# Pooling box sums cut to the columns and rows that are read, and two row copies moved earlier

### Which function is being tuned?

```python
POOL_WINDOWS = (2, 4, 8, 16)

def window_bounds(pos, w, length):
    lo = w // 2
    hi = w - 1 - lo
    return jnp.clip(pos - lo, 0, length), jnp.clip(pos + hi + 1, 0, length)

def pool_grid(xp, rows):
    ...
    for gi, w in enumerate(POOL_WINDOWS):
        r0, r1 = window_bounds(r, w, rows)
        c0, c1 = window_bounds(col, w, GRID_W)
        s = sat[:, :, :, gi]
        s_r1, s_r0 = s[:, r1], s[:, r0]
        tot = s_r1[:, :, c1] - s_r0[:, :, c1] - s_r1[:, :, c0] + s_r0[:, :, c0]
        cnt = ((r1 - r0)[:, None] * (c1 - c0)[None, :]).astype(jnp.float32)
        outs.append(tot / cnt[None, :, :, None])
    mean = jnp.stack(outs, axis=3)
    return (mean - xf).reshape(b_, n, POOL_GROUPS, POOL_GC)
```

### What does the change do?

For each window the column sums start from the token grid itself (first add of neighbours straight from it, with the edge columns copied), zeros are written only where they are read, and every add covers only the columns or rows that the result reads. The widest window (16 tokens a side on a grid of 8 rows) covers all rows for every token, so its row sums become one tree over the 8 rows (4, 2, 1) and a broadcast. The copy `row(5)` moves from behind the fourth gate scan to behind the second, and `row(7)` from behind four feature products to behind two.

```diff
--- before.py
+++ after.py
@@ -164,7 +164,7 @@
 ADA_HOME = (0, 1, 2, 3) + (0,) * 8
 ADA_TURN = (1, 1, 1, 1) + tuple(range(2, 10))
 NO_ROW = 4 * T * 4
-POOL_STEPS = sum(5 + 2 * (q + 1) for q in range(4))
+POOL_STEPS = sum((1 + q) + min(q + 1, 3) + 2 for q in range(4))
 
 
 def phase_first(nc, k, a, moe, ex):
@@ -900,23 +900,44 @@
             def windows(q):
                 half = 1 << q
                 x = poolT[:, q, :].rearrange("p (r c) -> p r c", c=64)
+                count = inv[q].rearrange("p (r c) -> p r c", c=64)
+                lo = 8 - half
+                mid = rows_[0][:, 8:16, :]
                 dve.wait_ge(ev_v, q + 1)
-                dve.memset(cols[0], 0.0)
-                boxed(dve.memset(rows_[0], 0.0))
-                boxed(dve.tensor_copy(cols[0][:, :, 8:72], x))
+                if q < 3:
+                    dve.memset(rows_[0][:, lo:8, :], 0.0)
+                    if q:
+                        dve.memset(rows_[0][:, 16:15 + half, :], 0.0)
+                if q == 0:
+                    dve.tensor_copy(mid[:, :, 0:1], x[:, :, 0:1])
+                    boxed(dve.tensor_tensor(mid[:, :, 1:64], x[:, :, 0:63], x[:, :, 1:64], ALU.add))
+                else:
+                    if half > 2:
+                        dve.memset(cols[0][:, :, 72:70 + half], 0.0)
+                    dve.memset(cols[0][:, :, lo:7], 0.0)
+                    dve.tensor_copy(cols[0][:, :, 7:8], x[:, :, 0:1])
+                    dve.tensor_copy(cols[0][:, :, 71:72], x[:, :, 63:64])
+                    boxed(dve.tensor_tensor(cols[0][:, :, 8:71], x[:, :, 0:63], x[:, :, 1:64], ALU.add))
                 src = 0
-                for s in range(q + 1):
-                    n = 80 - (2 << s) + 1
-                    boxed(dve.tensor_tensor(cols[1 - src][:, :, 0:n], cols[src][:, :, 0:n], cols[src][:, :, (1 << s):(1 << s) + n], ALU.add))
+                for s in range(1, q + 1):
+                    n = 64 + 2 * half - (2 << s)
+                    dst = mid if s == q else cols[1 - src][:, :, lo:lo + n]
+                    boxed(dve.tensor_tensor(dst, cols[src][:, :, lo:lo + n], cols[src][:, :, lo + (1 << s):lo + (1 << s) + n], ALU.add))
                     src = 1 - src
-                boxed(dve.tensor_copy(rows_[0][:, 8:16, :], cols[src][:, :, 8 - half:72 - half]))
-                src = 0
-                for s in range(q + 1):
-                    n = 24 - (2 << s) + 1
-                    boxed(dve.tensor_tensor(rows_[1 - src][:, 0:n, :], rows_[src][:, 0:n, :], rows_[src][:, (1 << s):(1 << s) + n, :], ALU.add))
-                    src = 1 - src
-                box = rows_[src][:, 8 - half:16 - half, :]
-                boxed(dve.tensor_tensor(box, box, inv[q].rearrange("p (r c) -> p r c", c=64), ALU.mult))
+                if q < 3:
+                    src = 0
+                    for s in range(q + 1):
+                        n = 8 + 2 * half - (2 << s)
+                        boxed(dve.tensor_tensor(rows_[1 - src][:, lo:lo + n, :], rows_[src][:, lo:lo + n, :], rows_[src][:, lo + (1 << s):lo + (1 << s) + n, :], ALU.add))
+                        src = 1 - src
+                    box = rows_[src][:, lo:lo + 8, :]
+                    boxed(dve.tensor_tensor(box, box, count, ALU.mult))
+                else:
+                    box, part = mid, rows_[1]
+                    boxed(dve.tensor_tensor(part[:, 0:4, :], mid[:, 0:4, :], mid[:, 4:8, :], ALU.add))
+                    boxed(dve.tensor_tensor(part[:, 4:6, :], part[:, 0:2, :], part[:, 2:4, :], ALU.add))
+                    boxed(dve.tensor_tensor(part[:, 6:7, :], part[:, 4:5, :], part[:, 5:6, :], ALU.add))
+                    boxed(dve.tensor_tensor(box, part[:, 6:7, :].to_broadcast([P, 8, 64]), count, ALU.mult))
                 boxed(dve.tensor_tensor(x, box, x, ALU.subtract))
 
             def advance(step):
@@ -1029,10 +1050,11 @@
             dve.wait_ge(scan_ready, 1)
             dve.wait_ge(z_v, 1)
             for i in range(4):
+                if i == 2:
+                    row(5)
                 link(dve.scalar_tensor_tensor(out=cum[:, i, :], in0=cum[:, i, :], scalar=0.0, in1=el[:, i, :], op0=ALU.min, op1=ALU.subtract))
                 back = slice(None) if i < 2 else slice(None, None, -1)
                 dve.tensor_tensor_scan(cum[:, i, back], scanmask, cum[:, i, back], 0.0, ALU.mult, ALU.add).then_inc(cum_done, 1)
-            row(5)
             dve.wait_ge(cum_done, 4)
             for i in range(4):
                 lastp = 63 if i < 2 else 0
@@ -1051,10 +1073,10 @@
             for d in range(2):
                 dd = slice(2 * d, 2 * d + 2)
                 dve.tensor_tensor(el[:, dd, :], el[:, dd, :], kT[:], ALU.mult).then_inc(feat, 1)
+            row(7)
             for d in range(2):
                 dd = slice(2 * d, 2 * d + 2)
                 dve.tensor_tensor(ei[:, dd, :], ei[:, dd, :], kT[:, :, 0:T], ALU.mult).then_inc(feat, 1)
-            row(7)
             col(7)
             dve.wait_ge(ev_a, 6)
             for d in range(2):
```

### What does the profiler show before the change?

One profiled execution on the slowest core, in us unless ns is written; L12 is line 12 of the kernel. 1 busy time (PEld: TensorE's weight loads), 2 busy tenths in 40 slices (PEclk: granted clock), 3 DMA queues, 4 the chain that ended last, 5 costly groups with the idle time before them and its releaser, 6 DMA issues. The chain is left out here.

```text
span 2129.3 us, 42403 instructions
## 1 busy us (share of the span) xinstructions
PE 1973.0 (93%) x17831; PEld 1051.8 (49%) x17831; DVE 938.8 (44%) x1809; ACT 378.7 (18%) x628; POOL 298.5 (14%) x389
## 2 busy tenths in 40 slices
PE   6999978998899999999899986999989999999998
PEld 4545543443243443434243433546576568884443
DVE  3933453332233332323232335385465465546564
ACT  3410331111011111111111113323133210000000
POOL 1000002221222222222122221002220000000000
PEclk9999988999999999999899998999997999999999
DMA  9623868999999999999999998500101402224441
GB/s 355 220 81 134 302 235 350 411 412 424 425 424 424 424 424 424 424 425 423 425 422 424 418 423 313 176 0 1 54 13 41 169 21 99 79 80 164 162 178 59
DMA packets 123717, 557.01 MB, mean 262 GB/s; under 512 B 16114, under 2 KB 19286, under 8 KB 74322
## 3 DMA queue, kind: packets, MB, share of 16 engines
q1 hardware_dynamic: 114032, 536.21, 62.7%
q0 software_dynamic: 8256, 16.83, 2.1%
q10 hardware_dynamic: 1282, 1.75, 0.3%
HBM read 542.53 MB, written 16.92 MB: 263 GB/s over the span
## 5 line engine op out<-in xcount | busy, mean ns | idle before, releaser
L1441 PE MATMUL ps<-W,x_modulated 128*32 128x512 f32 x2640 | 322.7, 613 | 38.1 <-DMA W<-in_w_gu 27.3
L1573 DVE TENSOR_SCALAR gate<-ps 128x256 f32<-128x256 f32 x77 | 32.7, 424 | 561.7 <-PE ps L1445 561.7
L1441 PEld LDWEIGHTS ps<-W,x_modulated 128*32 128x32 f32 x2640 | 91.5, 111 | 222.0 <-issue 159.7
L1441 PE MATMUL ps<-W_high,x_modulated 128*32 128x512 f32 x1376 | 172.9, 609 | 13.9 <-DMA W_high<-in_w_gu 11.4
L1533 ACT ACTIVATE sig<-gate 128x256 f32<-128x256 f32 x81 | 33.8, 417 | 828.2 <-DVE gate L1573 789.9
L1457 PE MATMUL ps<-W,hidden_turned 128*32 128x256 f32 x2736 | 164.3, 383 | 0.0
L2010 PE MATMUL ps<-turned_rows,W 128*128 128x512 f32 (+1 forms) x336 | 139.7, 574 | 1.7 <-PEq L132 1.3
L1457 PEld LDWEIGHTS ps<-W,hidden_turned 128*32 128x32 f32 x2736 | 102.0, 112 | 62.1 <-issue 19.7
L3059 PE MATMUL ps<-turned_rows,W 128*128 128x256 f32 x512 | 116.4, 380 | 2.4 <-PE ps L3059 2.2
L1371 POOL DMA_INDIRECT x_rows<-moe_xn,rows_idx x81 | 108.0, 1333 | 69.1 <-POOL rows_idx L1377 68.2
L3217 PE MATMUL ps<-W,mix_room 128*128 128x512 f32 x256 | 115.2, 593 | 1.7 <-PEq L2365 1.5
(11 more groups left out here) (609 smaller groups left out, 2812.0 us busy)
## 6 DMA issues: line engine op xcount, KB each, us to landing
W<-in_w_gu SPq DMA_DIRECT2D x139, 1024.0 KB, 26.9
W<-in_w_down SPq DMA_DIRECT2D x71, 1024.0 KB, 27.5
W_high<-in_w_gu SPq DMA_DIRECT2D x69, 1024.0 KB, 26.4
W_high<-in_w_down SPq DMA_DIRECT2D x35, 1024.0 KB, 26.3
W<-in_mlp_w SPq DMA_DIRECT2D x32, 1024.0 KB, 6.5
W<-in_w_ada SPq DMA_DIRECT2D x12, 2048.0 KB, 9.0
turned_rows<-in_w_gu SPq DMA_DIRECT2D x24, 1024.0 KB, 25.9
h<-in_w_gu SPq DMA_DIRECT2D x24, 1024.0 KB, 27.1
```

Of the source, the lines that this page charges most:

```text
L1441: last = pe.matmul(gu_out(j), xs[:, kk, :], quarter(ex.view(n), j), start=kk == 0, stop=False)
L1573: dve.tensor_scalar(gate[:], gu_bank[:, 0:256], SWIGLU_LIMIT, None, ALU.min).then_inc(gated, 1)
```

### How fast was the old version?

| what | value |
|---|---|
| device time, median of 3 (lowest, highest) | 2130.93 us (2129.55, 2131.53) |
| the profiled execution's own time | 2131.14 us |
| its span in the trace | 2129.3 us |
| TensorE busy | 1973.0 us, 93% |
| VectorE busy | 938.8 us, 44% |
| ScalarE busy | 378.7 us, 18% |
| mean granted TensorE clock | 0.964 of full speed |

### Faster or slower?

The kernel needs nearly the same time, 0.25% less.

| | before | changed |
|---|---|---|
| device time, median (lowest, highest), 20 runs each | 2132.78 us (2128.21, 2136.56) | 2127.47 us (2123.82, 2131.08) |
| profiled execution: its own time, span | 2131.14 us, 2129.3 us | 2126.3 us, 2124.5 us |
| VectorE busy | 938.8 us | 919.4 us |
| TensorE busy | 1973.0 us | 1972.8 us |
| mean granted TensorE clock | 0.964 | 0.964 |

The ratio is 0.9975 with a 95% interval of 0.9969 to 0.9982: 5.3 us faster, between 3.8 and 6.6 us. VectorE lost 19.4 us of work.

The account below looks back on a forecast made before the run. The prediction took TensorE to set the pace from 49 to 120 us; its four waits, 0.60 + 0.25 + 0.89 + 2.74 = 4.48 us, would go and the gain reach the end: 2126.5 us, between 2124.8 and 2129.4 us.

Parts of the forecast that it names:

- What bounds the stretch: From 49 to 120 us: TensorE sets the pace at full granted clock, so it can gain no more than its four waits.
- What VectorE saves: VectorE's four windows: about 7 us saved in the widest, 4 to 5 us in each smaller, roughly 20 us in all.
- That each wait would end: TensorE's four waits: first windows end earlier, scans 4 to 5 us earlier, seventh copy near 110 us, wanted at 115.
- The size of the sum: TensorE's four waits up to 120 us: 0.60 + 0.25 + 0.89 + 2.74 = 4.48 us gained.
- That the gain reaches the end: Experts' stage, saturated by DMA: first loads are released by TensorE's progress, so it starts 4.5 us earlier and keeps the gain.
- The way to the slower side: Second block's stretch: mean granted clock 0.92 instead of 0.94, costing 9.2 us, time 2135.7 us; chance of slower 0.04.

### Why was the prediction right?

The prediction was 2126.5 us, between 2124.8 and 2129.4 us, as 4.4 us less than the 2130.93 us then measured for the kernel before; measured over 20 runs each were 2127.47 and 2132.78 us, 5.3 us less. That the time itself came within 1.0 us is in part luck: the kernel before measured 1.85 us more over 20 runs than over the 3 that were known, the gain was 0.9 us larger than forecast, and the two in part cancel. A gain of over 0.2% had a chance of 0.55; it was 0.25%, with an interval of 0.18 to 0.31%. Step by step:

**What bounds the stretch.** The prediction held that TensorE sets the pace from 49 to 120 us, and that the change can win only TensorE's four waits there, 0.60, 0.25, 0.89 and 2.74 us, whatever work leaves VectorE. These were waits for VectorE to read a pool projection out of PSUM (0.60), for its copies of the fifth and the seventh piece of the modulation vector, which TensorE transposes (0.25 and 2.74), and for a key eviction by ScalarE that hangs on VectorE's gate scans (0.89). That they ended is the main cause of the measured outcome, and it is shown: the trace of the changed kernel has none of the four waits, and the distance from TensorE's first gate product to the transpose of the seventh modulation piece fell from 63.79 to 58.59 us, by 5.20 us. With every box sum left out it was still 58.59 us. So of VectorE's time only what ended these waits counts: its busy time fell by 19.4 us for the 5.20 us, and another 17 us left out gave nothing.

**What VectorE saves.** Forecast: about 7 us in the widest window, 4 to 5 us in each smaller one, about 20 us in all. Measured: the widest went from 13.3 to 5.7 us (7.6), the smaller ones from 7.2 to 2.9, 9.6 to 4.8 and 11.7 to 7.0 us (4.3, 4.8, 4.7). The Trainium skill (VectorE: DVE Perf Modes, "The TRN2 errata — SBUF-src ops pay a fixed extra latency per instruction") gives a float32 `tensor_tensor` of N elements (N + 151) / 0.96 ns. The traces agree: 0.69 us for 512 elements and 1.69 us for the old add of 1472. So an add cut from 1472 to 512 elements won 1.00 us, while the shortest add of the new tree, 64 elements, still took 0.23 us.

**That each wait would end.** Forecast: the seventh copy near 110 us, where its transpose wants it at 115. Measured: the copy at 110.08 us, the transpose at 115.13 us. Forecast for the scans: an end 4 to 5 us earlier. Measured: the last one ended 33.5 us after TensorE's first gate product in place of 37.9 us, 4.3 us earlier, enough for both waits in the middle. More was not to be had there, since VectorE, once it had less to do, waited 3.00 us for ScalarE ahead of the scans. With the two copies back in their old places and the new box sums, no wait returned (58.59 us again, ratio 0.9981, 0.9970 to 0.9992), so the moves add nothing to the new sums. Without the new sums they won 2.1 us of the 5.2 (61.68 us); the new widest window alone won 2.9 us (60.90 us) by ending the same wait of 2.74 us. The parts overlap and must not be added.

**The size of the sum.** This is the term that was mis-sized: 4.48 us forecast, 5.20 us measured from start to start. The prediction priced each wait at the idle time listed for it. That time counts from the listed end of the group of matmuls ahead, an end that is modelled in this profile, and where nothing waits, the next group starts ahead of that end. The last projection of q, in front of the transpose of the seventh piece, shows it, before (first fence) and changed (second fence):

```profile
109.66 7.13 PE L590 MATMUL ps<-W_high,W 128*128 128x512 f32 x16
```

```profile
108.16 7.13 PE L590 MATMUL ps<-W_high,W 128*128 128x512 f32 x16
```

Both are listed as 7.13 us long. The transpose behind them started at 119.54 and at 115.13 us, so from start to start lay 9.88 us before and 6.97 us after: the wait of 2.74 us was worth 2.91 us. In the same way the other three, listed as 0.60, 0.25 and 0.89 us, were worth 0.66, 0.42 and 1.16 us. That makes 5.15 us; the rest, 0.05 us, lies between the other groups.

**That the gain reaches the end.** Forecast: the experts' stage, with the DMA engines full (424 GB/s), begins its stream earlier by the gain and keeps it. Measured: from the last load of `w_out`, which opens the stream, to the last expert 1056.2 us before and 1056.4 us after, and from there to the end 857.6 and 857.1 us. With VectorE work put in ahead of the stream that held TensorE up by 20.0 us, the two distances were 1056.0 and 859.5 us, and by the ratios the end came 20.0 us later, give or take some 3.6 us. A smaller hold-up of 4.6 us gave a ratio to before of 0.9999 (0.9986 to 1.0013), so the gain was lost again. Why the stream's start moved with TensorE is in the waits of the DMA queue: it had waited 9.6 us for TensorE's last projections, before and after alike, when it issued the last load of `w_out`. What was put in also held up the routing of tokens, so it is not shown apart that the first loads, and not the routing, carry the shift.

**The way to the slower side.** A lower clock in the second block was priced at 9.2 us. It did not come: the granted clock between 1240 and 1700 us was 0.94 in both profiles.

What stays open: the measured 5.3 us (3.8 to 6.6) and the 5.20 us agree better than the interval can vouch for, and the last 857 us vary by up to 4 us between profiles of different kernels, without a cause that these runs show.

### What carries over to other kernels?

Price a cut on an engine that is not the bottleneck by the waits that the bottleneck engine has on it, one by one, and follow each to the next: with the two copies moved up and the old box sums, the wait of 0.25 us only moved on to the next one, which grew from 0.89 to 1.50 us. Take the worth of a wait from start to start of the groups around it, where the trace has the same groups without the wait. Once those waits are gone, stop: 17 us more of box sums could be left out without moving a mark. When a stage behind streams with full DMA engines, ask what releases its first loads; here TensorE's progress releases them, and the 5.2 us won ahead of it arrived whole.

### What did the runs show of the hardware?

Two waits of the same length had different prices. Before the change TensorE waited 2.74 us for the seventh copy and went on at a granted clock of 1.00, as the row of this stretch shows:

```profile
119.50:125.00 5.50, 5.46 (x14) 2.59 (x15) 4.87 (x6) 0.00 (x0) 0.00 (x0) 1.00 0.84 322
```

In the changed kernel with 19 clears put in on VectorE ahead of each of six state updates, TensorE also waited 2.74 us, after work in which it had been busy throughout as well, and then a group of 16 small products took 1.07 us, where the next group of this form took 0.68:

```profile
172.15 1.07 PE L620 MATMUL ps<-h,W 64*64 64x128 f32 x16 [2.74 <-DVE turned_rows L951]
...
182.88 0.68 PE L620 MATMUL ps<-h,W 64*64 64x128 f32 x16
```

The mean granted clock of the 5.5 us behind that wait was 0.69; behind a wait of 2.18 us, with 12 clears in each place, it was 0.69 over 5.5 us too. Whether a short wait costs more than itself can't be read from its length in these traces. The Trainium skill (TensorE: Matmul & The Clock Gate, "What's actually happening") tells of two states alone, 1.2 and 2.4 GHz; stretches with a mean of 0.50 (from 302 to 319 us in the changed kernel, where TensorE has little work) and of 1.00 (from 50 to 120 us) agree, and a mean of 0.69 is then a mix of both.

The start of the experts' stage showed the reverse, time lost on TensorE that cost nothing. In the changed kernel (second fence) the first 48 matmuls took longer than before (first fence):

```profile
323.94 6.68 PE L1480 MATMUL ps<-W,x_modulated 128*32 128x512 f32 x48 [7.40 <-DVE x_modulated L1557]
...
339.45 3.64 PE L1500 MATMUL ps<-W,hidden_turned 128*32 128x256 f32 x64
```

```profile
319.71 8.27 PE L1502 MATMUL ps<-W,x_modulated 128*32 128x512 f32 x48 [7.66 <-DVE x_modulated L1579]
...
336.81 3.64 PE L1522 MATMUL ps<-W,hidden_turned 128*32 128x256 f32 x64
```

TensorE was ahead by 4.23 us at the first of them; at the first group of the down projection (339.45 us before, 336.81 us after) it was ahead by 2.64 us. The granted clock was 0.53 from 319 to 326 us in the changed kernel, and 0.74 from 323 to 330 us before. By the last expert the lead was 4.29 us again (1271.73 and 1267.44 us). So in this stage, which runs at the pace of its DMA stream, 1.6 us lost on TensorE at the start was made up.
